# GpSimd makes the low halves of tiles 1, 3 and 5 in two post-norms of a float32 kernel

**Profiler page.** One profiled execution on the slowest core, in us unless ns is written; L12 is line 12 of the kernel. 1 busy time (PEld: TensorE's weight loads), 2 busy tenths in 40 slices (PEclk: granted clock), 3 DMA queues, 4 the chain that ended last, 5 costly groups with the idle time before them and its releaser, 6 DMA issues.

```text
span 3032.9 us, 47690 instructions
## 1 busy us (share of the span) xinstructions
PE 2908.1 (96%) x20002; PEld 2336.4 (77%) x20002; DVE 1821.5 (60%) x2306; ACT 1190.3 (39%) x1769; POOL 538.9 (18%) x228
## 2 busy tenths in 40 slices
PE   8999988889899999999899999999899999999999
PEld 6877777777688888888688767666688788878887
DVE  3156778751798999444885455555556555554445
ACT  4155555632645555321543343344334333221112
POOL 3310122221100000444141200000021000034342
PEclk9999999999999999999999999999999999999999
DMA  6433430012422222332444633545544233342222
GB/s 209 152 115 112 126 114 25 27 39 82 150 73 82 82 83 85 124 111 84 132 156 142 206 111 118 158 125 144 194 135 132 94 111 111 125 160 83 111 84 111
DMA packets 250199, 350.09 MB, mean 115 GB/s; under 512 B 11377, under 2 KB 183546, under 8 KB 249986
## 3 DMA queue, kind: packets, MB, share of 16 engines
q1 hardware_dynamic: 235010, 299.85, 30.9%
q10 hardware_dynamic: 14976, 47.19, 4.1%
HBM read 238.17 MB, written 108.82 MB: 114 GB/s over the span
## 4 chain that ended last, share of the span: by engine, by line
PE 87%; DVE 5%; issue 3%; DMA 2%; ACT 2%; SPq 1%; POOL 0%; DVEq 0%; ACTq 0%
PE ps L480 36%; PE ps L3159 17%; PE ps L2929 10%; PE ps L2095 5%; PE ps L664 4%; PE ps L1512 4%; PE ps L2146 2%; PE ps L2165 2%; PE ps L2123 1%; PE ps L1575 1%; DMA vraw<-proj 1%; PE ps L2126 1%; PE ps L1553 0%; PE ps L506 0%; PE ps L2131 0%
## 5 line engine op out<-in xcount | busy, mean ns | idle before, releaser
L446 POOL TENSOR_TENSOR wl<-wraw,wh 128x1024 fp32r<-128x1024 f32 x62 | 157.3, 2538 | 1117.7 <-ACT wh L441 1108.0
L2734 DVE SCALAR_TENSOR_TENSOR y<-ps,token_s,y 128x1024 f32<-128x1024 f32 x120 | 154.1, 1284 | 164.1 <-PE ps L480 163.9
L480 PE MATMUL ps<-xh,wh 128*128 128x512 f32 x752 | 238.1, 398 | 5.6 <-DVE yb L1318 1.4
L480 PE MATMUL ps<-xl,wh 128*128 128x512 f32 x752 | 233.8, 392 | 0.0
L480 PE MATMUL ps<-xh,wl 128*128 128x512 f32 x752 | 233.5, 392 | 0.0
L441 ACT ACTIVATE wh<-wraw 128x1024 fp32r<-128x1024 f32 x78 | 82.3, 1056 | 270.4 <-PE ps L480 206.5
L480 PEld LDWEIGHTS ps<-xh,wh 128*128 128x128 f32 x752 | 139.9, 190 | 47.5 <-issue 10.4
L2996 DVE TENSOR_TENSOR y<-ps,y 128x1024 f32<-128x1024 f32 x79 | 96.8, 1225 | 125.6 <-PE ps L480 125.6
L2795 POOL TENSOR_TENSOR d2l<-d2raw,d2h 128x2048 fp32r<-128x2048 f32 x16 | 73.9, 4620 | 526.0 <-ACT d2h L2786 526.0
L480 PEld LDWEIGHTS ps<-xl,wh 128*128 128x128 f32 x752 | 142.6, 190 | 30.4
L480 PEld LDWEIGHTS ps<-xh,wl 128*128 128x128 f32 x752 | 142.3, 189 | 30.2
(11 more groups left out here) (487 smaller groups left out, 7468.9 us busy)
## 6 DMA issues: line engine op xcount, KB each, us to landing
wraw<-in_w_in SPq DMA_DIRECT2D x48, 512.0 KB, 4.7
r_raw<-in_w_up SPq DMA_DIRECT2D x38, 512.0 KB, 3.8
residual<-src ACTq DMA_DIRECT2D x32, 512.0 KB, 5.0
w_raw<-in_w_up SPq DMA_DIRECT2D x32, 512.0 KB, 5.1
act_d<-act SPq DMA_DIRECT2D x32, 512.0 KB, 6.2
d2raw<-in_w_down SPq DMA_DIRECT2D x16, 1024.0 KB, 4.9
f2raw<-act_d SPq DMA_DIRECT2D x16, 1024.0 KB, 7.1
proj<-stage SPq DMA_DIRECT2D x30, 512.0 KB, 3.0
```

The costliest lines, as they stand in the source:

```text
L446: nc.gpsimd.tensor_tensor(wl[:, s, :, :], wraw[:, s, :, :], wh[:, s, :, :].bitcast(F32), ALU.subtract).then_inc(w_lo, 1)
L480: mm = nc.tensor.matmul(ps[:, bank + h, :], w, x[:, h * HALF:(h + 1) * HALF], start=start and k == 0, stop=stop and k == 2)
L2734: ins = nc.vector.scalar_tensor_tensor(out=y[:, m, :], in0=bank2(2 + m % 2), scalar=token_s2[:, m:m + 1], in1=y[:, m, :], op0=ALU.mult, op ...
```

**Timings so far.**

| what | value |
|---|---|
| time, median of 3 runs | 3031.89 us |
| time of the profiled execution, its span | 3034.62 us, 3032.9 us |
| TensorE matmul busy | 2908.1 us (96%) |
| VectorE busy | 1821.5 us (60%) |
| ScalarE busy | 1190.3 us (39%) |
| GpSimd busy | 538.9 us (18%) |
| chain that ended last, by engine | PE 87%, DVE 5%, issue 3%, DMA 2%, ACT 2% |
| GpSimd, low half of a weight tile (L446), 62 times | 157.3 us, mean 2538 ns |
| VectorE, residual add (L2568), 16 times | 1277 to 1285 ns each |
| first post-norm, second post-norm | about 778 to 810 us, about 1469 to 1500 us of the span |

**Reference program.**

```python
def rms_norm(x, g, eps=NORM_EPS):
    y = x32 * lax.rsqrt(jnp.mean(x32 * x32, axis=-1, keepdims=True) + eps)
    return (y * g.astype(jnp.float32)).astype(x.dtype)
...
        h = h + rms_norm(mix @ w_out[l], ln_attn_post[l])   # first post-norm
        hn = rms_norm(h, ln_ffn_pre[l])
        u = causal_dwconv(hn @ w_up[l], conv_w[l], conv_b[l])
...
        h = h + rms_norm(f, ln_ffn_post[l])                 # second post-norm
...
        h = rms_norm_2(x, norm1[l])                         # block 2
        proj = h @ w_in[l]
```

**Change tried.** In both post-norms, for tiles 1, 3 and 5, VectorE no longer makes `xl`. ScalarE makes `xh`, then at once `y` (ahead of the square, where it came behind it), and GpSimd subtracts `xh` from `y` to get `xl`. TensorE waits for GpSimd's semaphore `tile_lo` on these tiles, besides the earlier count of VectorE's low halves. ScalarE's first writes that may overwrite `y` after the post-norm wait for GpSimd as well.

```diff
+        POOL_TILES = (1, 3, 5)
+        def lows(r):
+            return sum(q < KT or q % KT not in POOL_TILES for q in range(r))
...
@@ paced_units (TensorE)
-                pe.wait_ge(x_lo, r0 + kt + 1)
+                pe.wait_ge(x_lo, lows(r0 + kt + 1))
+                if kt in POOL_TILES:
+                    pe.wait_ge(tile_lo, len(POOL_TILES) * (k // 2 - 1) + POOL_TILES.index(kt) + 1)
@@ post_add (VectorE)
-            dve.wait_ge(x_lo, r0 + kt - 1)
+            dve.wait_ge(x_lo, lows(r0 + kt - 1))
+            if kt >= 2 and kt - 1 in POOL_TILES:
+                dve.wait_ge(x_hi, r0 + kt)
@@ post_norm (VectorE)
-                prep_dve(dve, r0 + kt, q0 + kt, pre_gain)
+                if kt not in POOL_TILES:
+                    prep_dve(dve, r0 + kt, q0 + kt, pre_gain)
+        def post_norm_pool(pool, k):
+            for i, kt in enumerate(POOL_TILES):
+                done = len(POOL_TILES) * k + i
+                pool.wait_ge(tile_scaled, done + 1)
+                nc.gpsimd.tensor_tensor(xl[:, kt, :], y[:, kt, :], xh[:, kt, :].bitcast(F32), ALU.subtract)\
+                    .then_inc(tile_lo, 1)
@@ post_norm_act (ScalarE)
             for kt in range(KT):
+                if kt in POOL_TILES:
+                    act.wait_ge(added, KT * k + kt + 1)
+                    nc.scalar.activation(xh[:, kt, :], src[:, kt % 2, :], ACT.Identity, scale=col(pre_gain, kt))\
+                        .then_inc(x_hi, 1)
+                    nc.scalar.activation(y[:, kt, :], src[:, kt % 2, :], ACT.Identity, scale=col(pre_gain, kt))\
+                        .then_inc(tile_scaled, 1)
+                    act.wait_ge(x_hi, r0 + kt + 1)
+                    square_act(act, q0 + kt, src[:, kt % 2, :])
+                    act.dma_start(residual[kt], src[:, kt % 2, :]).then_inc(src_stored[kt % 2], 16)
+                    continue
...
@@ the programs of GpSimd and ScalarE
+            post_norm_pool(pool, 0)
-            pool.wait_ge(x_lo, 16)
+            pool.wait_ge(x_lo, lows(16))
...
+            act.wait_ge(tile_lo, len(POOL_TILES))
             t7_round(act, 0, 1)
```

More of the change, by code:

```diff
@@ L405, in build_program @@
         rstd_ready = sem("rstd_ready")
+        tile_scaled = sem("tile_scaled")
+        tile_lo = sem("tile_lo")
         w_loaded = [sem(f"w_loaded{s}") for s in range(2)]
@@ L3356, in _ @@
             post_norm_loads(sp, 1)
-            sp.wait_ge(x_lo, 17)
+            sp.wait_ge(x_lo, lows(17))
             sp.dma_start(small[0:FOX_HEADS, 5:6], a["forget_bias"]).then_inc(fa_loaded, 16)
@@ L3542, in _ @@
                         split_lo(pool, U_FA + k, k)
+            post_norm_pool(pool, 1)
             split_lo(pool, U_QKV2 + 1, (U_QKV2 + 1) % 2)
-            pool.wait_ge(x_lo, 24)
+            pool.wait_ge(x_lo, lows(24))
             nc.gpsimd.memset(fa_ones[:, :], 1.0).then_inc(fa_set, 1)
@@ L3699, in _ @@
             round2(act, 0)
+            act.wait_ge(tile_lo, 2 * len(POOL_TILES))
             t7_round(act, 1, 1)
```

**Forecast.** TensorE was taken to set the post-norm's pace, so relieving VectorE gains nothing. Tile 1's delays of 2.6 to 5.2 us and about 1 us of clock were summed as 3031.9 + 5 = 3036.8 us, range 3032.0 to 3042.0 us.

**Effect.** About level: a run takes 0.19% more time than it did.

The kernel after took 3038.97 us, the median of 16 runs; the kernel before took 3032.22 us in its 16 runs beside them. The ratio is 1.0019, with a 95% interval of 1.0012 to 1.0026, which is 5.8 us (3.6 to 7.9). It is a small loss, clear of the noise. The two medians themselves lie 6.75 us apart, inside that interval. One of the 16 runs after fell into a slow state (3972.03 us at a granted clock of 0.68); the ratio leaves it out. The profiled execution after took 3038.91 us, its span 3037.2 us (before 3034.62 and 3032.9 us).

The account below looks back on a forecast made before the run.

Parts of the forecast that it names:

- No gain from the relief of VectorE: Both post-norms: three low halves, about 1.3 us each, leave VectorE, but off the path that sets the end; no gain.
- The delay at tile 1: Tile 1, each post-norm: later square and GpSimd's low half start TensorE's products 1.3 to 2.6 us later; 2.6 to 5.2 us together.
- The clock: Tile 1: TensorE's pause may hold its granted clock low for part of the tile; 1 us or so in all.
- the strongest other side: Clock at half for all of tile 1, both post-norms, some 2.5 us each beside full delays; 3042 us; slower by over 0.2%, chance 0.38.
- Tiles 3 and 5 in time: After tile 1 TensorE is busy throughout and late by tile 1's delay, so tiles 3 and 5 come in time.
- The sum: Whole kernel: 3031.9 us before plus 5 us gives 3036.8 us.
- the likeliest case: Whole kernel's time stays within 0.2% of before; chance 0.58.

Follow-up runs that it names:

- all pauses at tile 1 filled: The whole change with unread matmuls put into TensorE's two pauses at tile 1 of each post-norm, against the kernel before; 3038.8 us, ratio 1.0018.

**Why the prediction was right, and which term was mis-sized.**

The measured outcome is a loss of 5.8 us (ratio 1.0019, interval 1.0012 to 1.0026; 3038.97 us). Its main cause is tile 1 of each post-norm, where TensorE stood still twice, for ScalarE's later square and for GpSimd's later low half, 3.79 us in all, and because of that ran more of its products at 1.2 GHz. In the trace the two stretches from TensorE's sums of tile 0 to VectorE's next reciprocal grew by 6.90 us, so the clock is about the other 3 us. With GpSimd making the low half of tile 1 alone, the ratio was 1.0022 (interval 1.0013 to 1.0032), the whole loss. With only ScalarE's order changed and all low halves left on VectorE, the stretches still grew by 4.02 us; as a time that kernel was not told apart from before (1.0007, interval 0.9998 to 1.0016).

- **No gain from the relief of VectorE: right.** The forecast was that TensorE sets the pace and VectorE's three saved low halves don't count. From 795 to 813 us after the change TensorE is busy for 18.00 of 18.00 us. The relief did not even stay with VectorE: from the first to the last residual add the first post-norm took 27.59 us, where it had taken 25.92, and the second 26.00 after 25.91. In the two post-norms these adds waited 4.0 us for residual stores, where before there was no such wait. On the changed tiles the store is issued behind `xh`, 1.2 us after the add, where it had followed at once (783.04 against 781.82 us; before 784.31 against 784.27 us).
- **The delay at tile 1: right in place and size.** The forecast was products 1.3 to 2.6 us later in each post-norm. From the sums of tile 0 to tile 1's first product it had been 4.88 and 4.75 us and is now 6.58 and 6.56 us, later by 1.70 and 1.81 us. GpSimd took 2.71 us in the first of these, near the mean of 2.54 us and not the 3.81 us taken as the upper end.
- **The clock: the mis-sized term.** It was put at 1 us or so in all, for a pause that holds the clock low during part of tile 1. Counted: 15 pairs of product matmuls ran at 1.2 GHz against 7 before, each some 0.4 us longer (a pair starts every 0.86 us instead of every 0.46 us), is 3.2 us. It was also tested: with only tile 1 handed over and TensorE's pauses filled with matmuls that nobody reads, tile 1's products ran at full clock, the two stretches shrank by 2.82 us, and the ratio was 1.0011 after 1.0022 (intervals 1.0003 to 1.0020 and 1.0013 to 1.0032). The pauses cost clock. In the first post-norm they kept it low, as the forecast had it; in the second it had already risen (the sums of tile 1 took 0.64 us, at 2.4 GHz) and fell back during the pauses of 0.96 and 1.27 us, which the forecast didn't foresee. What was named as the strongest other side, a clock at half for all of tile 1, did happen in the first post-norm, but at smaller delays than the full ones. The Trainium skill (TensorE: Matmul & The Clock Gate, section "What's actually happening") says that the array's clock has two states, 1.2 and 2.4 GHz, chosen by how busy the engine has lately been; the trace agrees, with 0.50 in the stretch from 787 to 791 us after the change and a mean of 0.75 before, where the clock rose within it.
- **Tiles 3 and 5 in time: right, but for a narrower reason than it seems.** Behind the delay of tile 1 they brought no pause. Handed over alone they did: 3.94 us of pauses, 4.85 us more in the stretches, ratio 1.0010 (interval 1.0001 to 1.0018). There was never much in hand behind tile 1: before the change the low half of tile 3 had been ready 1.2 us before its use. The costs of the tiles don't add up, since the delay that one makes hides the next.

The sum was 5 us, and the outcome of 5.8 us lay within the range and, by a hair, in the likeliest case, within 0.2%: that it fell on this side and not beyond is luck, as the two medians lie 0.22% apart. Part of the closeness is luck too. The sum took about 4 us for the waiting, which was 3.5 us of its 2.6 to 5.2, and 1 us for the clock, which was about 3; the 6.9 us of the stretches are not all in the 5.8 us of the time. How much of the 3 us of clock is lost in the time and not only in these stretches stays open at the runs' precision: the intervals of the kernels with and without filled pauses overlap.

**What to carry to other kernels.**

Before work is moved off an engine, look which engine has no idle time in that stretch: here TensorE had 19.00 of 19.00 us busy, so VectorE's relief could bring nothing, while a slower producer and a later square could cost. The place to price a longer hand-over is the first tile behind a serial step, where the consumer has no backlog and its clock is still low; each pause there can be paid twice (3.79 us of pauses, 6.90 us of stretch here). It is not the only such place: with tiles 3 and 5 handed over alone, two pauses at tile 3 brought three slow pairs, though the clock had been full for some 7 us before the first of them. And an engine's freed time is only real if its other waits (a slot freed by a store, a port) don't come in its place.

**What the runs showed of the hardware.**

- A pause of TensorE of only 0.7 us in the first 5 us after it starts went with a later rise of the clock: with ScalarE's order alone changed, 7 pairs of products ran at 1.2 GHz in both post-norms, against 4 and 3. With two matmuls in the pause it was 3 and 4.
- A clock that has risen also falls back after short pauses. Two pauses with only the sums between them, of 0.96 and 1.27 us after the change, of 0.98 and 1.28 us with tile 1 alone, and of 1.16 and 1.28 us at tile 3 with tiles 3 and 5 alone, took the granted clock from 1.00 to 0.50 in one post-norm each. One pause of 1.28 us alone did not.
- VectorE and GpSimd delay each other, and it depends on which came first. After the change VectorE's low half took 1.84 us instead of 1.28 beside GpSimd's subtraction (784.12 to 786.83 us). With all pauses at tile 1 filled, a residual add that began 0.28 us after GpSimd's operation of 2.39 us took 3.19 us. The other way round, GpSimd's subtractions took 2.71 and 3.08 us when they began 0.46 and 0.82 us before the end of a residual add. The multiplication by the spread in PSUM kept its 1.21 us beside GpSimd. The Trainium skill (SBUF — State Buffer, section "Who interferes with whom") says that a VectorE instruction with two SBUF inputs contends with a GpSimd one that reads SBUF, and that whichever comes first keeps the port. By that rule the trace agrees: 3.19 less 1.28 is 1.91 us, and GpSimd had 2.11 us left; 1.84 less 1.28 is 0.56 us, and it had 0.77 us left. The delay was each time 0.2 us shorter than what was left.
- The delays of producers in a pipeline of this kind are not additive here: the stretches grew by 4.85 us with tiles 3 and 5 and by 5.50 us with tile 1, and by 6.90 us with all three.
